# Shifted copies for a depthwise convolution made two chunks at a time, with a layer norm, an output norm and a load moved to other stages

**Profiler page.** How to read it: one execution, slowest core, us unless ns; L and a number is a source line. 1 busy time by engine, 2 the same in 40 slices (tenths; PEclk the granted TensorE clock), 3 DMA queues, 4 the chain that set the end, 5 groups by cost and what they waited for, 6 DMA issues and landing times.

```text
span 1252.2 us, 19050 instructions; the slowest of 8 cores (1230.4 to 1252.2 us)
## 1 busy us (share of the span) xinstructions
PE 1077.2 (86%) x6729; PEld 516.9 (41%) x6850; DVE 588.4 (47%) x1106; ACT 443.8 (35%) x764; POOL 434.0 (35%) x387
## 2 busy tenths in 40 slices
PE   1576675899889999969979999989979999969995
PEld 1333342444445555434334444434434444424442
DVE  1688398355992123425894223446890224330002
ACT  2111233427346314225345424135256234046500
POOL 4325842153264126243164027052251135220011
PEclk9997786999989999979989999989989999979998
DMA  9999599799659999986846977955845646423421
GB/s 175 158 175 164 98 168 167 185 190 172 127 113 143 185 170 195 247 235 138 160 106 127 195 189 208 267 194 142 211 112 168 199 164 218 154 96 135 141 95 68
DMA packets 40781, 205.19 MB, mean 164 GB/s; under 512 B 4032, under 2 KB 4544, under 8 KB 26688
## 3 DMA queue, kind: packets, MB, share of 16 engines
q0 software_dynamic: 20304, 76.68, 41.9%
q1 hardware_dynamic: 20384, 127.28, 30.9%
HBM read 237.71 MB, written 45.34 MB: 226 GB/s over the span
## 4 chain that ended last, share of the span: by engine, by line
PE 60%; DVE 21%; DMA 8%; issue 5%; POOL 3%; ACT 2%; DVEq 0%; POOLq 0%; ACTq 0%; SPq 0%
PE ps L647 18%; PE ps L625 12%; DVE r2f L937 6%; PE ps L534 5%; DVE pooled L937 5%; PE ps L603 4%; DMA ring<-wblk 4%; PE ps L514 4%; PE ps L582 4%; PE ps L559 2%; PE ps L482 2%; DMA xT<-xin 2%; DVE tqn L937 2%; PE ps L477 2%; DMA yo<-xT 2%
## 5 line engine op out<-in xcount | busy, mean ns | idle before, releaser
L625 PE MATMUL ps<-s_t,ring 128*128 128x512 bf16 x987 | 228.3, 383 | 7.4 <-issue 3.2
L647 PE MATMUL ps<-r2f,ring 128*128 128x512 bf16 x1001 | 220.6, 379 | 1.2
L1588 POOL TENSOR_TENSOR accN<-accN,tqn 128x512 f32<-128x512 f32 x84 | 107.4, 1278 | 306.0 <-ACT tqn L1278 302.4
L625 PEld LDWEIGHTS ps<-s_t,ring 128*128 128x128 bf16 x1024 | 97.4, 99 | 128.3 <-issue 21.3
L647 PEld LDWEIGHTS ps<-r2f,ring 128*128 128x128 bf16 x1024 | 99.7, 98 | 120.2 <-issue 1.7
L1113 DVE SCALAR_TENSOR_TENSOR xT<-ps,modT,xT 128x512 f32<-128x512 f32 x32 | 24.0, 751 | 237.3 <-PE ps L647 237.3
L534 PE MATMUL ps<-h,ring 128*128 128x512 bf16 x499 | 119.8, 395 | 18.2 <-ACT r2f L1392 17.6
L1564 POOL DMA_DIRECT2D ring<-wblk x72 | 53.0, 737 | 224.2 <-PE ps L647 73.7
L1278 ACT ACTIVATE tqn<-xT 128x512 f32<-128x512 f32 x84 | 52.3, 627 | 195.7 <-DVE xT L1113 151.5
L937 DVE COPY r2f<-aext 32x520 bf16<-32x520 bf16 x288 | 117.6, 408 | 3.8
L1428 ACT ACTIVATE ps<-ps 128x512 f32<-128x512 f32 x128 | 74.6, 583 | 63.5 <-PE ps L625 63.5
(11 more groups left out here) (169 smaller groups left out, 1322.4 us busy)
## 6 DMA issues: line engine op xcount, KB each, us to landing
ring<-wblk POOLq DMA_DIRECT2D x72, 1024.0 KB, 14.8
ring<-wscr SPq DMA_DIRECT2D x68, 1024.0 KB, 6.6
wscr<-ring SPq DMA_DIRECT2D x32, 1024.0 KB, 11.1
xT<-xin SPq DMA_DIRECT2D x8, 1024.0 KB, 13.8
yo<-xT SPq DMA_DIRECT2D x12, 512.0 KB, 6.9
yo<-xT SPq DMA_DIRECT2D x8, 256.0 KB, 2.3
ncs_old<-sconv SPq DMA_DIRECT2D x1, 1664.0 KB, 16.4
xT<-shist POOLq DMA_DIRECT2D x4, 272.0 KB, 7.7
```

What stands on the lines that cost most here:

```text
L625: m = pe.matmul(psum[b][:, 0:NT], lhsT=wcol(slot, k, jj), rhs=s_t[:, k, :], start=k == 0, stop=k == 7)
L647: m = pe.matmul(psum[b][:, 0:NT], lhsT=slot[:, k * 128:(k + 1) * 128], rhs=r2f[:, k * 512:(k + 1) * 512], start=k == 0, stop=k == 31)
L1588: pool.tensor_tensor(out=accN[:, :], in0=accN[:, :], in1=tq[i % 2][:, :], op=ALU.add).then_inc(s["pool_acc"], 1)
```

**Timings so far.**

- median of 3 runs: 1249.9 us (1244.36 to 1393.56)
- the profiled execution, its time and its span: 1253.75 us, 1252.2 us (slowest core)
- TensorE matmul busy: 1077.2 us, 86%
- VectorE, ScalarE, GpSimd busy: 588.4, 443.8, 434.0 us
- copy of 32x520 bf16 (L937, r2f), median; longest: 288 ns; 1959 ns
- `tensor_tensor` over 128x512 f32 (L880), mean: 683 ns
- TensorE's waits for copies in tile 2; tile 3: 11.7 us; 9.4 us

**Reference program.**

```python
h = rms(x) * (1 + sc1) + sh1                       # 2048 rows of 1024 channels for each core
a_val, a_gate, u, ga, gb = split(h @ w_in)         # 1024 -> 5 x 1024
a = a_val * sigmoid(a_gate)
cf = depthwise_conv(concat(hist, a), conv_w, width=31) + conv_b
cn = layernorm(cf) * ln_g + ln_b                   # over the 1024 channels
o_a = silu(cn) @ w_conv_out
pooled = trailing_mean(u, windows 2, 4, 8, 16 by channel group) - u
o_b = ((pooled @ pool_mix) * pool_scale) @ w_pool_out
m = sigmoid(ga) * o_a + sigmoid(gb) * o_b
x = x + g1 * (m @ w_out)
x = x + g2 * (relu((rms(x) * (1 + sc2) + sh2) @ w_ff1) ** 2 @ w_ff2)
y = rms(x) * final_g
# also: a group of 128 short sample sequences (4 rows each) through the same weights, and the new histories
```

**Modification.** The copies are made for two chunks at once, in instructions of 32 x 2 x 520, so the buffers hold pairs (two instead of three). VectorE makes half a pair in each of eight slots. In tile 0 ScalarE makes the copies shifted by 24 and evicts the convolution's result; its convolution chunks come two hooks later (j - 3 instead of j - 1), its layer norm's sums move from U to G0, and the normalization from G0 to G1, with the sample convolution's steps on VectorE begun earlier in U. In tiles 1 to 3 the slots of copies, convolutions, evictions and layer norm move as the tables show. The output norm of the tile before is applied in U and at the start of G0 instead of G1, and the next x tile is loaded at G0's third group instead of G1's fifth. `pmF` moves to `s_t`.

```diff
-COPY_AT = ... [("A", 3), ("A", 5), ("A", 7), ("F1", 0), ("F1", 3), ("F1", 6), ("F1", 9), ("F1", 12)]
-MULT_AT = ... [("A", 5), ("A", 7), ("F1", 2), ("F1", 4), ("F1", 7), ("F1", 10), ("F1", 13), ("F1", 16)]
-OUT_AT = ... [("A", 7), ("F1", 1), ("F1", 4), ("F1", 6), ("F1", 9), ("F1", 12), ("F1", 15), ("F1", 18)]
-LN_SUM_AT, LN_BC_AT = ("F1", 24), ("F2", 0)
-LN_AT = {("F2", 2 + 3 * c): c for c in range(NCH)}
+COPY_AT = ... [("A", 3), ("A", 5), ("A", 7), ("F1", 0), ("F1", 4), ("F1", 7), ("F1", 10), ("F1", 13)]
+MULT_AT = ... [("F1", 0), ("F1", 1), ("F1", 4), ("F1", 5), ("F1", 11), ("F1", 12), ("F1", 17), ("F1", 18)]
+OUT_AT = ... [("F1", 2), ("F1", 3), ("F1", 6), ("F1", 8), ("F1", 14), ("F1", 15), ("F1", 20), ("F1", 21)]
+LN_SUM_AT, LN_BC_AT = ("F1", 28), ("F2", 1)
+LN_AT = {("F2", 3 + 3 * c): c for c in range(NCH)}
...
-            def conv_rep(t, j):
-                q.wait_ge("dve_a", 8 * t + j + 1)
-                if j >= 3:
-                    q.wait_ge("pe_conv", 8 * t + j - 2)
...
-                for r in range(4):
+            def conv_rep(t, u):                      # VectorE: half u % 2 of pair u // 2
+                p, hf = divmod(u, 2)
+                q.wait_ge("dve_a", 8 * t + 2 * p + 2)
+                if p >= 2:
+                    q.wait_ge("pe_conv", 8 * t + 2 * p - 2)
...
+                for r in range(2 * hf, 2 * hf + (1 if t == 0 and hf == 1 else 2)):
                     for c in range(4):
-                        m = dve.tensor_copy(out=rep(t, j)[32 * r:32 * r + 32, c, :], in_=aext[32 * c:32 * c + 32, j, 8 * r:8 * r + AR])
+                        m = dve.tensor_copy(out=rep(t, p)[32 * r:32 * r + 32, :, c, :], in_=aext[32 * c:32 * c + 32, 2 * p:2 * p + 2, 8 * r:8 * r + AR])
                 m.then_inc(s["dve_rep"], 1)
...
+            def conv_rep(p):                         # ScalarE, tile 0: the copies shifted by 24
...
+                for c in range(4):
+                    m = act.activation(out=rep(0, p)[96:128, :, c, :], in_=aext[32 * c:32 * c + 32, 2 * p:2 * p + 2, 24:24 + AR], func=AF.Copy)
+                m.then_inc(s["act_rep"], 1)
+
+            def conv_out(j):                         # ScalarE, tile 0
...
+                act.activation(out=cf[:, j, :], in_=psum[bank_at["conv", 0, j]][:, 0:NT], func=AF.Identity, bias=vecs[:, CONV_B, j:j + 1], ...)
...
             def hook_A0(j):                          # TensorE, tile 0
-                if j >= 1:
-                    conv_pe(0, j - 1)
+                if j >= 3:
+                    conv_pe(0, j - 3)
             def hook_U0(j):
-                if j == 0:
-                    conv_pe(0, 7)
+                if j < 3:
+                    conv_pe(0, 5 + j)
-                if j == 4:
+            def hook_G00(j):
+                if j == 0:
                     ln_sum(0)
-                if j == 6:
+                if j == 3:
                     lb[0] = ln_bc(0)
...
             def hook_U0(j):                          # VectorE, tile 0
-                if j == 3:
+                if j == 2:
                     s_window(0)
-                if j in (5, 6, 7):
-                    s_conv(j - 5)
+                if j in (2, 4, 6):
+                    s_conv(j // 2 - 1)
             def hook_G00(j):
+                if j == 1:
+                    ln_stats(0)
-                ln_mul(0, j)
-                if j >= 1:
-                    ln_add(0, j - 1)
...
             def hook_G10(j):
+                if j < 6:
+                    for c in ((0,), (1,), (2,), (3,), (4, 5), (6, 7))[j]:
+                        ln_mul(0, c)
+                        if c > 0:
+                            ln_add(0, c - 1)
...
                 def hook_U(j):                       # VectorE, tiles 1 to 3
                     if j == 2:
                         norm_diag("n3", t - 1)
+                    if j >= 5:
+                        norm_apply("n3", t - 1, 2 * j - 10, 2 * j - 8)
-                def hook_G1(j):
-                    if j < 4:
-                        norm_apply("n3", t - 1, 2 * j, 2 * j + 2)
+                def hook_G0(j):
+                    if j == 0:
+                        norm_apply("n3", t - 1, 6, 8)
...
-                def hook_G1(j):                      # SyncE
-                    if j < 4:
-                        y_out(t - 1, 2 * j, 2 * j + 2)
-                    if j == 4 and t < LAST:
+                def hook_G0(j):
+                    if j == 0:
+                        y_out(t - 1, 6, 8)
...
+                    if j == 2 and t < LAST:
                         load_x(t + 1)
```

More of the change, by code:

```diff
@@ L53 @@
 pe_snorm_sum pe_snorm_bc pe_sln_sum pe_sln_bc pe_conv pe_smp pe_merge
-act_step act_scT act_sq act_h act_sd act_ssq act_ssd act_pmS act_sig act_ssig act_csq act_u act_su act_gate act_sgate
+act_step act_scT act_sq act_h act_sd act_ssq act_ssd act_pmS act_sig act_ssig act_rep act_cf act_csq act_u act_su act_gate act_sgate
 act_s2 act_lsq act_lsd act_silu act_slsq act_slsd act_ssilu act_r2 act_r2s act_merge
@@ L100, in limit @@
         return min(min(self.kept | {self.n - 1}) + RING, len(self.plan))
-COPY_AT = {s: c for c, s in enumerate([("A", 3), ("A", 5), ("A", 7), ("F1", 0), ("F1", 3), ("F1", 6), ("F1", 9), ("F1", 12)])}
-MULT_AT = {s: c for c, s in enumerate([("A", 5), ("A", 7), ("F1", 2), ("F1", 4), ("F1", 7), ("F1", 10), ("F1", 13), ("F1", 16)])}
-OUT_AT = {s: c for c, s in enumerate([("A", 7), ("F1", 1), ("F1", 4), ("F1", 6), ("F1", 9), ("F1", 12), ("F1", 15), ("F1", 18)])}
-LN_SUM_AT, LN_BC_AT = ("F1", 24), ("F2", 0)
-LN_AT = {("F2", 2 + 3 * c): c for c in range(NCH)}
+COPY_AT = {s: c for c, s in enumerate([("A", 3), ("A", 5), ("A", 7), ("F1", 0), ("F1", 4), ("F1", 7), ("F1", 10), ("F1", 13)])}
+MULT_AT = {s: c for c, s in enumerate([("F1", 0), ("F1", 1), ("F1", 4), ("F1", 5), ("F1", 11), ("F1", 12), ("F1", 17), ("F1", 18)])}
+OUT_AT = {s: c for c, s in enumerate([("F1", 2), ("F1", 3), ("F1", 6), ("F1", 8), ("F1", 14), ("F1", 15), ("F1", 20), ("F1", 21)])}
+LN_SUM_AT, LN_BC_AT = ("F1", 28), ("F2", 1)
+LN_AT = {("F2", 3 + 3 * c): c for c in range(NCH)}
 def block_plan():
@@ L210, in build_nc @@
         cf = sb("cf", [128, NCH, NT])
-        pooled = sb("pooled", [128, NCH, NT], BF16)
+        pooled_ = sb("pooled", [128, NCH * NT + 64], BF16)
+        pooled = pooled_[:, 0:NCH * NT].rearrange("p (c n) -> p c n", n=NT)
         r2f = sb("r2f", [128, 32 * 512 + 256], BF16)
@@ L259, in build_nc @@
         ssq = tqc[0]
[L261 to L265, removed]
+        rep_at = lambda a: a.rearrange("p (i q x) -> p i q x", i=2, x=AR)
+        rep_even = [rep_at(tqn[:].bitcast(BF16)[:, 0:8 * AR]), rep_at(r2f[:, 24 * 512 + 192:24 * 512 + 192 + 8 * AR])]
+        rep_odd = rep_at(pooled_[:, 0:8 * AR])
+        pmF = s_t[:].rearrange("p c n -> p (c n)").bitcast(F32)
         pmS = r2s[:].rearrange("p (g k c) -> p g k c", k=2, c=256)
@@ L270, in build_nc, with rep, cf_done @@
         flat = lambda a: a.rearrange("p c n -> p (c n)")
-        def rep(t, j):
-            return rep_po if j % 3 == 2 else (rep_r2 if t > 0 else rep_t0)[j % 3]
+        def rep(t, p):
+            return rep_odd if p % 2 else rep_even[t > 0]
+        def cf_done(t, j):
+            return ("act_cf", j + 1) if t == 0 else ("dve_cf", 8 * (t - 1) + j + 1)
         def xch(t, j):
@@ L401, in conv_pe @@
                 q.wait_ge("pool_wq", u + 1)
-                q.wait_ge("dve_rep", u + 1)
+                q.wait_ge("dve_rep", 2 * (u // 2) + 2)
+                if t == 0:
+                    q.wait_ge("act_rep", j // 2 + 1)
                 for g in range(8):
                     for c in range(4):
-                        m = pe.matmul(psum[b][32 * c:32 * c + 32, 0:NT], lhsT=wq[u % 3][:, 4 * g + c, :], rhs=rep(t, j)[:, c, g:g + NT], start=g == 0, stop=g == 7)
+                        m = pe.matmul(psum[b][32 * c:32 * c + 32, 0:NT], lhsT=wq[u % 3][:, 4 * g + c, :], rhs=rep(t, j // 2)[:, j % 2, c, g:g + NT], start=g == 0, stop=g == 7)
                 m.then_inc(s["pe_conv"], 1)
-                give(b, "dve_cf", u + 1)
+                give(b, *cf_done(t, j))
             def ln_sum(t):
@@ L684, in hook_U0 @@
             def hook_U0(j):
-                if j == 0:
-                    conv_pe(0, 7)
+                if j < 3:
+                    conv_pe(0, 5 + j)
                 if j in (3, 7):
                     mod_half(SC2, j // 7)
-                if j == 4:
+            def hook_G00(j):
+                if j == 0:
                     ln_sum(0)
-                if j == 6:
+                if j == 3:
                     lb[0] = ln_bc(0)
-            def hook_G00(j):
                 if j in (3, 7):
@@ L703, in hook_G10 @@
             def hook_G10(j):
-                if j == 0:
+                if j == 6:
                     ln_end(0, lb[0])
@@ L757, in hook_U @@
                         snorm_sum(3)
+                    if j == 5:
+                        nb["n3"] = norm_bc("n3", t - 1)
                     if t == 1 and j == 7:
```

(111 more changed lines are left out.)

**Effect.** The edit saved 6.1% of the run time.

The changed kernel takes 1172.4 us (median; 1170.7 to 1190.6) against 1248.3 us for the kernel before in the same comparison: ratio 0.939, 95% interval 0.936 to 0.943, so 76 us less. The 1190.6 us is an execution in which the cores of one die had a lower granted clock (0.94 to 0.96, against 0.96 to 0.97 on the other), and the ratio leaves such executions out. The profiled execution spans 1172.0 us on its slowest core, the other cores 1161.5 us and more.

What follows compares the result with a forecast made beforehand. The prediction took the TensorE chain as the bound, busy 1077 of 1252 us. Terms 28 + 8 + 20 + 15 = 71 us, less 15, gave 1250 - 56 = 1194 us, range 1170 to 1226.

Steps and rivals of the forecast that it cites:

- A pair costs 0.43 us instead of 0.58: Tiles 1 to 3: cheaper paired copies and later slots save 28 us of TensorE's waits, and 8 more for the clock.
- The waits of tile 3: TensorE's waits for VectorE's copies and the slow clock after them in tile 3 before the change, put at 9.4 us.
- The x load, issued some 20 us sooner: Tiles 1 and 2: an earlier load ends TensorE's wait for the sum of squares; 20 us, clock included.
- Tile 0 gains 15 us: Tile 0: VectorE loses about 28 us of copies and evictions, the layer norm's wait goes; only 15 us counted.
- 15 us are taken off for late weight blocks and a delayed bank: Deduction of 15 us for weight blocks now late and output-norm operations that delay a bank in the pooling stage.
- DMA's full windows: Tile 0: DMA already full outside two dips of 13 and 10 us, so only 15 us of gain was counted.
- The way to a slower kernel: Pairs cost two full copies, VectorE blocks gate two and pooling for 20 us, DMA eats the rest: 1262 us; slower 0.04.

**Why the prediction was right, and where its steps were not.**

**Main cause.** TensorE bounds the kernel, and the change took away most of its waits and the stretches at the lower clock behind them. The largest part is VectorE's cheaper copies: with all else of the change in place, but the copies made singly and at their old price (16 in 4.9 us against 8 paired ones in 3.5), the kernel took 1204.7 us instead of 1172.4, 32 us of the 76. The later slots of copies and convolutions, put alone into the kernel before, gave 14 us (5 to 23 us by the interval of the ratio, 0.982 to 0.996). The rest of the change, which lies between these two kernels, gave 31 us: in the changed kernel the output norm put back into gate two, with its stores and the load, cost 15 us, and tile 0's copies and evictions taken back from ScalarE cost 9 us; some 7 us of it have no experiment. The first of these prices was added to the kernel before and the others were taken from the changed kernel, so they need not add up exactly. The moved x load by itself gave none.

**A pair costs 0.43 us instead of 0.58, 11 us of VectorE less per tile; with slots that ask later, TensorE's waits for copies and the clock give 36 us.** Right in the mechanism and near in the size. Paired copies last 423 ns in the median (estimated 0.43), and the stages A, F1 and F2 of tiles 1 to 3, in the first two of which the convolutions run, are 39.5 us shorter. The slots alone took 16.7 us off these stages; with the rest of the change in place, single copies at the old price left them 25.5 us longer than pairs. The 11 us do not follow from the prices beside them: 64 pairs at 0.15 us make 9.6. That the 10.7 us measured (64 x 0.167) lie nearer to 11 is luck. The waits of tile 3, given as 9.4 us, are 9.9 with the two smallest. What the step did not see is that single copies take 0.299 us from one start to the next, a little over their own 288 ns, only because each starts when the one before has ended. Where two in a row had the same 32 source and the same 32 destination partitions, 16 took 4.04 us, 0.25 us each; with the source changing each time, 4.90 us. That order alone was worth 19 us of the kernel's time (1185.4 and 1204.7 us). The Trainium skill, "VectorE: DVE Perf Modes", section "Two Vector instructions with no wait between them", states that an instruction is held until all earlier ones have finished when its input or output starts in another group of 32 partitions than the last; these two orders agree with it. The same page of the Trainium skill, section "The TRN2 errata — SBUF-src ops pay a fixed extra latency per instruction", puts that fixed part at about 150 cycles; with the page's 0.96 GHz I estimate that at 156 ns. Here 520 more elements add 139 ns to 284 (423 - 284), which leaves 145 ns fixed, so the trace agrees to 11 ns.

**The x load, issued some 20 us sooner, takes 20 us of waits away.** The size was near (CO of tiles 1 and 2, the stage in which TensorE sums the squares of the new x tile, fell by 23 us), the reason was wrong. The slot of the load was not what held it: it goes into the buffer that y is stored from. In the kernel before, the queue stood 15.6 us in one wait for that store, and the load left only 38.4 us behind the first gate's start. With the output norm early and the load still in gate two's slot the time was 1172.3 us, the same as with the change; with the output norm back in gate two as well it was 1187.7 us. So the early output norm did it: without it 15 us of the kernel's time came back, and 11.9 of the 23 us in these two stages. What is left goes in part with how long the store took: before, TensorE's wait in tile 1's CO was 10.1 to 11.1 us on the four cores on which 16 to 20 us went by from the first y store to the load, and 4.4 to 5.5 us on the four with 9 to 10 us, and the slowest core, whose trace is read here, was one of the first. With the output norm put back, it was 9.4 us from store to load on the profiled core, and TensorE waited 4.9 to 6.7 us on all eight. What made the store slow on four cores before was not isolated.

**Tile 0 gains 15 us, since VectorE loses 28 us of copies and evictions and the layer norm's wait goes.** The gain was 18.8 us, but for other reasons in part. The cheaper copies gave it almost nothing: with single copies at the old price on VectorE tile 1 began at 273.1 us, with pairs at 272.2. ScalarE's share was measured at 9 us of the kernel's time, of which 5 us show in tile 0 of the profiled execution. What the prediction didn't name are four waits of TensorE for ScalarE's evictions in the gates, 17.6 us on the profiled core and 13.7 to 17.7 us on the eight, which are gone. In the kernel before, ScalarE's steps of the normalization stood between these evictions in the first gate; that their move to the second gate freed them fits the program, but it was not tried alone. The gates as a whole did not get shorter (75.4 and 76.4 us), as other waits took their place: 9.2 us for the layer norm's statistics, 5.2 us for weights and 3.6 us for ScalarE; the gain stands in A and U, 20 us shorter together. The layer norm's move and the convolution's later hooks were not tried alone, so how the other 10 us divide is open; the stage starts of tile 0 also differ by some 4 us between kernels that are the same there (PO starts at 217.1, 216.8 and 213.0 us). The layer norm's wait did not go: it was 10.4 us in U, the pooling stage, and is 9.2 us in G0, the first gate, now for VectorE's statistics behind the sample convolution's steps. The new slots also left 14.2 us of waiting for the last pair of copies.

**15 us are taken off for late weight blocks and a delayed bank.** This is the step that failed, and it makes 15 of the 22 us between the 1194 us forecast and the 1172 us measured. From tile 1 on, TensorE has not one wait for weights on the profiled core of the changed kernel (one of 2.1 us on one of the other seven), and the output norm in the pooling stage delays no bank: that stage is about 1 us longer by the broadcast that moved there, and the gates shorter by the same. DMA's full windows, read as a limit, were none in these tiles: from 360 to 440 us of the changed kernel DMA's share is 0.97 and TensorE is busy for all of it. The waits for blocks that did grow, 9.6 us in tile 0's A and 5.2 us in its gates, lie inside the 18.8 us.

**The way to a slower kernel, a pair at the price of two copies and VectorE blocking gate two and the pooling stage,** did not come about: pairs cost 0.43 us, and from 280 to 1000 us TensorE is busy at least 39.86 of every 40 us.

**What to carry to other kernels.**

Where one engine feeds another in small pieces, look at the start-to-start time of a run of its instructions, not only at the length of one: merging two copies saved 28% of them, and merely ordering them so that every two neighbours share their source and destination partitions saved 16% (4.04 us for 16 instead of 4.79), and either moved the whole kernel, by 32 and by 19 us, since the consumer was waiting. Before a load is moved earlier, look for what its queue waits on; if that is the store of the buffer it fills, it is the work before the store that must move. Busy DMA windows alone are no reason to discount a gain; waits of the consumer for a block are.

**What was unexpected in the hardware.**

VectorE's small copies stretch when GpSimd works. In tile 0's U stage of the changed kernel eight paired copies took 15 us instead of 3.5, and one of them 5.74 us; the first row is of VectorE's timeline, the second of the chain that ended last, the others of GpSimd's timeline:

```profile
98.61 14.99 DVE L946 COPY pooled<-aext 32x1040 bf16<-32x1040 bf16 x8
```

```profile
101.44 5.74 DVE pooled L946
```

```profile
101.87 1.31 POOL L1646 TENSOR_TENSOR acc<-acc,cf 128x512 f32<-128x512 f32 x1
103.12 1.29 POOL L1647 TENSOR_TENSOR acc<-acc,tqc 128x512 f32<-128x512 f32 x1
104.35 1.91 POOL L1636 TENSOR_TENSOR wq<-mask,cwr_sb 128x1024 bf16<-128x1024 bf16 x1
```

That copy, from 101.44 to 107.18 us, outlasts three GpSimd instructions that start behind it. On all eight cores the longest copy of this stretch took 5.73 to 5.75 us. The Trainium skill, "SBUF — State Buffer", section "Who interferes with whom", states that when VectorE runs in a two-port mode, it and GpSimd contend for a shared pair of ports: whichever issues first has it for its whole instruction, and the other is blocked. The trace agrees that they hinder each other, though no row names the mode, and it shows besides a copy that lasts through three GpSimd instructions in a row. The 14.2 us that TensorE waits in tile 0's U are for this pair; how much of them GpSimd makes is not shown. Taking GpSimd's work out of that stretch was not tried.
